# Final normalization of the last group of an encoder block: where the row scales are kept, and how the last unit is summed and scaled

**Profiler page.** The page is one execution under the profiler, slowest core; times in us unless marked ns, Lnnn a source line. Parts: engine busy times, 40 slices in busy tenths (PEclk is TensorE's granted clock), DMA queues, the critical chain, the costliest instruction groups (busy, mean ns, idle before and its releaser), DMA issues.

```text
span 1421.6 us, 22027 instructions; the slowest of 8 cores (1419.0 to 1421.6 us)
## 1 busy us (share of the span) xinstructions
PE 1382.5 (97%) x8580; PEld 805.3 (57%) x8580; DVE 672.7 (47%) x1014; ACT 315.3 (22%) x573; POOL 119.3 (8%) x195
## 2 busy tenths in 40 slices
PE   5999999999999999999999999999999999999995
PEld 3666666666666655554455554445555445555475
DVE  4656777766533344433234444224344323444366
ACT  4613444442333311110001111001111001111231
POOL 1100000000010000000000000000000000100232
PEclk9999999999999999999999999999999999999997
DMA  9793332323964554444435443426444343940024
GB/s 222 193 149 58 61 54 53 60 52 68 242 139 80 95 92 74 75 74 71 73 65 101 77 76 59 81 42 115 75 75 75 70 78 65 166 89 16 0 84 155
DMA packets 34501, 126.15 MB, mean 89 GB/s; under 512 B 3936, under 2 KB 4064, under 8 KB 32352
## 3 DMA queue, kind: packets, MB, share of 16 engines
q0 software_dynamic: 23360, 97.30, 40.5%
q1 hardware_dynamic: 11040, 27.44, 5.8%
HBM read 213.63 MB, written 8.39 MB: 156 GB/s over the span
## 4 chain that ended last, share of the span: by engine, by line
PE 90%; DVE 4%; issue 2%; DMA 2%; ACT 1%; SPq 0%; POOL 0%; DVEq 0%; ACTq 0%; POOLq 0%
PE ps L614 22%; PE ps L634 21%; PE ps L654 16%; PE ps L490 14%; PE ps L550 8%; PE ps L689 3%; DVE arena L1062 1%; DMA arena<-xA 1%; PE ps L466 1%; PE ps L538 1%; PE ps L525 1%; PE ps L455 1%; DMA arena<-w_kv 1%; PE ps L511 1%; PE ps L509 1%
## 5 line engine op out<-in xcount | busy, mean ns | idle before, releaser
L614 PE MATMUL ps<-arena 128*128 128x342 bf16 x2112 | 317.3, 308 | 0.0
L634 PE MATMUL ps<-arena 128*128 128x512 bf16 x1408 | 315.5, 380 | 0.0
L614 PEld LDWEIGHTS ps<-arena 128*128 128x128 bf16 x2112 | 205.9, 97 | 110.5
L490 PE MATMUL ps<-arena 128*128 128x342 bf16 (+1 forms) x1536 | 237.0, 309 | 0.1
L634 PEld LDWEIGHTS ps<-arena 128*128 128x128 bf16 x1408 | 137.9, 98 | 164.4 <-issue 0.2
L654 PE MATMUL ps<-arena 128*128 128x512 bf16 x1056 | 228.4, 379 | 0.0
L832 ACT ACTIVATE arena<-arena 128x1024 f32<-128x1024 f32 x44 | 54.6, 1241 | 607.4 <-DVE arena L1034 607.4
L490 PEld LDWEIGHTS ps<-arena 128*128 128x128 bf16 x1536 | 145.6, 97 | 68.1 <-issue 0.4
L654 PEld LDWEIGHTS ps<-arena 128*128 128x128 bf16 x1056 | 103.3, 98 | 124.6
L1034 DVE TENSOR_TENSOR arena<-ps,arena 128x1026 f32<-128x1026 f32 x44 | 54.0, 1227 | 207.8 <-PE ps L614 207.6
L1057 DVE TENSOR_TENSOR arena<-ps,arena 128x512 f32<-128x512 f32 x96 | 66.4, 692 | 156.8 <-PE ps L654 156.6
(11 more groups left out here) (92 smaller groups left out, 917.6 us busy)
## 6 DMA issues: line engine op xcount, KB each, us to landing
arena<-w_gate POOLq DMA_DIRECT2D x44, 512.0 KB, 6.1
arena<-w_up POOLq DMA_DIRECT2D x44, 512.0 KB, 6.2
arena<-w_down POOLq DMA_DIRECT2D x16, 1408.0 KB, 12.5
arena<-w_in POOLq DMA_DIRECT2D x32, 512.0 KB, 6.2
arena<-xT SPq DMA_DIRECT2D x16, 513.0 KB, 20.0
arena<-w_out POOLq DMA_DIRECT2D x16, 512.0 KB, 6.6
arena<-xB SPq DMA_DIRECT2D x16, 321.0 KB, 15.0
arena<-xA SPq DMA_DIRECT2D x16, 320.0 KB, 15.4
```

What stands on the lines that cost most here:

```text
L490: ins = e.matmul(ps[:, bk * 512:bk * 512 + n], lhsT=m.wob[:, (b + 4) % 8, kc, :], rhs=m.h1T[:, kc, c0:c0 + n], start=(kc == 0), stop=(kc = ...
L614: ins = e.matmul(ps[:, (GATE_BANK + k) * 512:(GATE_BANK + k) * 512 + SEG], lhsT=m.gub[:, sl, kc, :], rhs=m.h2T[:, kc, SEG * k:SEG * (k + 1 ...
L634: ins = e.matmul(ps[:, off:off + w], lhsT=m.gub[:, sl, kc, :], rhs=m.h2T[:, kc, cc:cc + w], start=(kc == 0), stop=(kc == 15))
```

**Timings so far.**

| | before |
|---|---|
| time, median of 3 runs | 1426.9 us (1425.11 to 1427.76) |
| profiled execution: time, span | 1422.69 us, 1421.6 us |
| spans of the 8 cores | 1419.0 to 1421.6 us |
| TensorE busy | 97% of the span |
| chain that ended last | PE 90%, DVE 4%, issue 2%, DMA 2%, ACT 1% |
| TensorE (L689) in the last group, before the last stretch | 1340 to 1406.6 us |
| 1406.6 to 1421.6 us: TensorE busy | 2.05 us |

**Reference program.**

```python
def rms_norm(x, w):
    xf = x.astype(jnp.float32)
    y = xf * lax.rsqrt(jnp.mean(xf * xf, axis=-1, keepdims=True) + EPS)
    return (y * w.astype(jnp.float32)).astype(x.dtype)
...
        h = rms_norm(x, ffn_norm_w[l])
        g = dwconv3(h @ w_gate[l], ffn_conv_w[l], ffn_conv_b[l])
        x = x + (jax.nn.silu(g) * (h @ w_up[l])) @ w_down[l]
    return rms_norm(x, final_norm_w)
```

**Modification.** The sums of part p now go to PSUM bank p instead of bank 7. Exp writes the row scales back to that bank, and VectorE's scaling reads them there. For the last part, the fourth unit's squares aren't added by GpSimd: TensorE sums `acc3` (three units) and `sq3` (the fourth) in one accumulation. ScalarE multiplies the last part's residual by the norm's weight, chunk by chunk, after each square. The last scaling is then three VectorE multiplications of four chunks each, with the scales in PSUM broadcast over the chunks, and one on GpSimd, for which a second Exp writes the scales to SBUF too.

```diff
 # sp_program: stores
-            e.wait_ge(s.yo, 16 * p + 4 * (q + 1))
+            if p < 3:
+                e.wait_ge(s.yo, 16 * p + 4 * (q + 1))
+            elif q < 3:
+                e.wait_ge(s.yo, 48 + q + 1)
+            else:
+                e.wait_ge(s.yp, 1)
 # pool_program
-        for j in range(1, len(part_units(p))):
+        for j in range(1, len(part_units(p)) - (1 if p == 3 else 0)):
...
+    e.wait_ge(s.xw, 4)
+    e.wait_ge(s.r3, 9)
+    nt = PARTS[3][1]
+    e.tensor_tensor(out=m.yt[3][:, 12:16, :], in0=m.xpart(3, 12, 4), in1=m.r3bc[1][:, 0:nt].unsqueeze(1).to_broadcast([128, 4, nt]),
+                    op=ALU.mult).then_inc(s.yp, 1)
 # pe_program, part_sums
-        done = sum(len(part_units(q)) - 1 for q in range(p + 1))
-        e.wait_ge(s.acc3s, done)
-        if p >= 1:
-            e.wait_ge(s.r3, 2 * p - 1)
+        units = sum(len(part_units(q)) for q in range(p + 1))
+        last = p == len(PARTS) - 1
+        e.wait_ge(s.acc3s, units - p - 1 - (1 if last else 0))
         for q in range(r):
-            ins = e.matmul(ps[:, 7 * 512:7 * 512 + nt], lhsT=m.onesf, rhs=m.acc3[p % 2][:, q * nt:(q + 1) * nt],
-                           start=(q == 0), stop=(q == r - 1))
+            ins = e.matmul(ps[:, p * 512:p * 512 + nt], lhsT=m.onesf, rhs=m.acc3[p % 2][:, q * nt:(q + 1) * nt],
+                           start=(q == 0), stop=(q == r - 1 and not last))
+        if last:
+            e.wait_ge(s.sq3s, units)
+            for q in range(r):
+                ins = e.matmul(ps[:, p * 512:p * 512 + nt], lhsT=m.onesf, rhs=m.sq3[(units - 1) % 2][:, q * nt:(q + 1) * nt],
+                               start=False, stop=(q == r - 1))
 # act_program, part_scales
+        r3 = ps[:, p * 512:p * 512 + nt]
         e.wait_ge(s.st3_mm, p + 1)
-        if p >= 2:
-            e.wait_ge(s.yo, 16 * (p - 1))
-        e.activation(out=rr, in_=ps[:, 7 * 512:7 * 512 + nt], func=AF.Ln, scale=1.0 / D, bias=m.epsT).then_inc(s.r3, 1)
+        e.activation(out=rr, in_=r3, func=AF.Ln, scale=1.0 / D, bias=m.epsT).then_inc(s.r3, 1)
         e.wait_ge(s.r3, 2 * p + 1)
-        e.activation(out=rr, in_=rr, func=AF.Exp, scale=-0.5).then_inc(s.r3, 1)
+        e.activation(out=r3, in_=rr, func=AF.Exp, scale=-0.5).then_inc(s.r3, 1)
+        if p == 3:
+            e.wait_ge(s.r3, 8)
+            e.activation(out=rr, in_=rr, func=AF.Exp, scale=-0.5).then_inc(s.r3, 1)
 # act_program, after each unit's square
+            if p == 3:
+                e.wait_ge(s.sq3s, u + 1)
+                for dc in range(dc0, dc0 + r):
+                    x = m.xres[:, dc, 1 + t0:1 + t0 + nt]
+                    ins = e.activation(out=x, in_=x, func=AF.Copy, scale=par[:, P_WF + dc:P_WF + dc + 1])
+                ins.then_inc(s.xw, 1)
 # dve_program
-        e.scalar_tensor_tensor(out=x if p == 0 else m.yt[p][:, dc, :], in0=x, scalar=par[:, P_WF + dc:P_WF + dc + 1],
-                               in1=m.r3bc[p % 2][:, 0:nt], op0=ALU.mult, op1=ALU.mult).then_inc(s.yo, 1)
+        e.scalar_tensor_tensor(out=x if p == 0 else m.yt[p][:, dc, :], in0=ps[:, p * 512:p * 512 + nt],
+                               scalar=par[:, P_WF + dc:P_WF + dc + 1], in1=x, op0=ALU.mult, op1=ALU.mult).then_inc(s.yo, 1)
+
+    def final_quarter(q):
+        nt = PARTS[3][1]
+        e.wait_ge(s.xw, q + 1)
+        e.tensor_tensor(out=m.yt[3][:, 4 * q:4 * q + 4, :], in0=ps[:, 3 * 512:3 * 512 + nt].unsqueeze(1).to_broadcast([128, 4, nt]),
+                        in1=m.xpart(3, 4 * q, 4), op=ALU.mult).then_inc(s.yo, 1)
...
-        for dc in range(16):
-            final_scale(len(PARTS) - 1, dc)
+        for q in range(3):
+            final_quarter(q)
```

More of the change, by code:

```diff
@@ L298, in __init__ @@
         self.yo = s("yo")
+        self.yp = s("yp")
+        self.xw = s("xw")
 def build_program():
```

**Predicted.** TensorE was taken to bound the kernel until 1380 us, then VectorE. Savings of 3.3 us to the last addition, 2.0 behind it and 2.3 in scaling summed to 7.6 us, giving 1419.5 us, range 1416.5 to 1422.5.

**Effect.** New time over old: 0.9933, so faster.

| | before | after |
|---|---|---|
| time, median of 4 runs | 1426.01 us (1423.3 to 1427.76) | 1416.11 us (1415.61 to 1417.11) |
| ratio after/before | | 0.9933, 95% interval 0.9917 to 0.9948 |
| profiled execution: time, span | 1422.69 us, 1421.6 us | 1415.77 us, 1414.7 us |

The kernel became 9.9 us faster, and its time lies 0.4 us under the lower end of the range. A change of 0.7% is clear of the noise here: the slowest of the four executions of after is 6 us under the fastest of before.

The account below looks back on a forecast made before the run.

Parts of the forecast that it names:

- VectorE's gaps come from GpSimd and go with an operand in PSUM: Scalings beside GpSimd's addition: two SBUF operands make VectorE wait, three taking 3.14 instead of some 2.3 us; PSUM scales remove gaps.
- The stall and the clock behind it vanish, and TensorE ends some 4.1 us earlier: TensorE around the second part's sums: 2.1 us of stall, 1.6 us of clock, 0.4 us at the third part's sums.
- VectorE's last addition to the residual comes 3.3 us earlier: End of the last group: TensorE's gain, less ScalarE's hold, plus gaps gone in the third part, gives 3.3 us.
- the hold by ScalarE's weight multiplications: Eight multiplications at 0.25 to 0.31 us ahead of the third part's Ln and Exp hold VectorE's scaling by about 2 us.
- Behind that addition 2 us are saved, as TensorE sums at the low clock: After the last addition: GpSimd's 2.06 us leave the chain, partly replaced by TensorE's low-clock sums of three units; 2 us net.
- Three passes instead of sixteen scalings save 2.3 us: Last part's scaling: sixteen taking 4.29 us become three passes of about 0.65 us, GpSimd's beside them; 2.3 us saved.
- The store behind is unchanged at 2.1 us: After the last scaling, the output store was to stay at 2.1 us, adding nothing to the saving.
- The table of ScalarE's functions might be reloaded: Rival: reloads at 1.28 us per change between Copy, Ln and Exp, and VectorE's gaps staying, give 1431 us; no separate chance.

**Why the prediction was right in its mechanism and missed its range.**

The main cause of the gain is that VectorE's last scaling no longer reads both operands from SBUF while GpSimd adds squares. With the scales kept in PSUM alone the kernel took 1418.4 us against some 1426 us (ratio 0.995), and with that one piece taken back out of the changed kernel it took 1423.5 us against 1416.11 us. The change acts only on the stretch from the sums of the first part's squares to the end, "the tail". On the slowest core it was 56.5 us long before, 49.4 us with the PSUM scales alone, 47.3 us when TensorE summed the last unit's squares as well, and 47.8 us with the whole change.

- *VectorE's gaps come from GpSimd and go with an operand in PSUM.* Right. Three scalings of 128x512 took up to 3.14 us before and 2.06 us after. With both operands left in SBUF and GpSimd's additions cut to one column they took 2.07 us, so it was GpSimd. The Trainium skill says so too, in "SBUF — State Buffer", section "SBUF: two separate sides": VectorE with two SBUF inputs and a GpSimd operation that reads SBUF want one exclusive pair of ports, and the loser is blocked. The traces agree, with the numbers above and with GpSimd's additions, 1.09 us after and up to 2.06 us before. The remedy follows from that sentence: with one operand in PSUM, VectorE has a single SBUF input left.
- *The stall and the clock behind it vanish, and TensorE ends some 4.1 us earlier.* Right: 4.5 us on the slowest core. Before, TensorE stood idle for 2.06 us there on all eight cores, but the clock fell behind it on three of them only, the slowest among them: from the second part's sums to the third's it took 13.0 us on those and 11.35 us on the other five. After, it took 10.75 us on all eight. On the five the whole tail shrank by 6.2 to 7.3 us and not by 8.7 us.
- *VectorE's last addition to the residual comes 3.3 us earlier.* Mis-sized: 4.2 us. A scaling without gap was put at 0.77 us for 128x512 and takes 0.69 us, and the hold by ScalarE's weight multiplications was put at 2 us and is 1.6 us (in 1.47 us of it VectorE stands idle for the third part's scales).
- *Behind that addition 2 us are saved, as TensorE sums at the low clock.* This is the step that failed most: 3.3 us. From the start of the last addition to the end of the sums it took 6.06 us before and 2.74 us after. The forecast kept the 2.05 us of the low clock for each group of sums. But the sums of the three earlier units now stand in the middle of what was TensorE's idle time, 1.71 us after its last product, and the fourth unit's follow 0.66 us behind them; the granted clock stayed at 1.00 and each group took 1.13 us on the slowest core. With only this piece added to the PSUM scales the stretch fell from 4.76 to 2.74 us, and both groups took 1.13 us on all eight cores. Why the clock holds on one core and not on another stays open: with the whole change the second group took 1.74 and 2.05 us on two cores, and behind 3.23 us of standing idle, with the PSUM scales alone, the one group took anything from 1.13 to 2.05 us.
- *Three passes instead of sixteen scalings save 2.3 us.* Right in itself: 4.29 to 1.89 us.
- *The store behind is unchanged at 2.1 us.* Wrong: 3.3 us. From the last scaling's end to the span's end it was 2.1 to 2.3 us on every core of the kernels with sixteen scalings, and 2.9 to 3.5 us on those of the two kernels with three passes. The scaling of a quarter now takes some 0.63 us instead of 1.07 us, about as long as its store, and GpSimd's quarter is ready before VectorE's third. From 1411.1 to 1413.9 us the DMA moved the four quarters of 256 KB without a pause, at some 380 GB/s, or an estimated 0.7 us each; before, it paused between them. No run took this apart further.
- *The table of ScalarE's functions might be reloaded.* It wasn't: one load in the last group, as before.

The terms as measured give 4.2 + 3.3 + 2.4 - 1.2 = 8.7 us, against 7.6 forecast. It was luck that this sum is not further off: the store, put at no change, hid 1.2 of the 2.3 us by which the terms ahead of it were too small. The start of the sum was 0.9 us too high besides: the kernel before had a median of 1426.9 us in the three executions that the forecast went by, and has 1426.01 us in four. The rest up to the 9.9 us between the medians, 1.2 us, lies within the interval of the ratio (some 7.4 to 11.8 us of 1426 us): executions differ by a few us before the last group is reached, and the profiled one of before was faster than its timed ones. No run here shows that the change caused that rest, and without it the time would lie inside the range.

The three passes with their weight multiplications earned nothing that the traces show. The tail was 47.3 us long without them, with the other two pieces in, and 47.8 us with them: 2.3 us less scaling were paid for by 1.6 us by which the last addition came later, as ScalarE made the third part's scales late, and 1.1 us of stores at the end. By the medians, 1417.13 us without them and 1416.11 us with them, a gain of 1 us isn't excluded.

**What to carry to other kernels.**

When VectorE shows gaps between back-to-back instructions, see whether GpSimd works in them, and whether the VectorE instruction reads two tensors from SBUF; one operand in a free PSUM bank took it out of GpSimd's way here at no cost of its own (2.06 us against 2.07 us for three scalings). Fill an idle stretch of TensorE in the end chain with work that is ready: the sums behind it then ran at the high clock here, on six of eight cores in the changed kernel. Before shortening the last step, ask how long its output takes to store, and what ScalarE must now do ahead of it.

**What was not expected of the hardware.**

- GpSimd's wait can span several VectorE instructions. An addition of one column, 0.19 us alone, took 2.23 us while VectorE ran eight scalings of 128x256 from SBUF back to back (0.24 us on three of the eight cores, in the same place), and 1.16 us beside eight of 128x128. Both times it ended 0.05 us behind them (spans on GpSimd are rough).
- Either engine can be the one that waits, in the same place of the same kernel. In the changed kernel with the scales of three parts back in SBUF, eight scalings of 128x256 took 4.08 us and the full GpSimd addition beside them 1.15 us on five cores; on the other three the scalings took 3.24 us and the addition 3.13 us.
- A stall of the same 2.06 us on all eight cores cost three of them the clock and five nothing.
- A scaling of 128x512 in f32 takes 0.69 us with its scales in PSUM, whatever GpSimd adds beside it, and as long with them in SBUF when GpSimd's additions are cut to one column.
